# Weight blocks multiplied one at a time into 256 PSUM columns of both row halves

**Trace summary.** The page is one execution under the profiler, slowest core; times in us unless marked ns, Lnnn a source line. Parts: engine busy times, 40 slices in busy tenths (PEclk is TensorE's granted clock), DMA queues, the critical chain, the costliest instruction groups (busy, mean ns, idle before and its releaser), DMA issues.

```text
span 254.9 us, 2419 instructions; the slowest of 8 cores (251.7 to 254.9 us)
## 1 busy us (share of the span) xinstructions
PE 219.0 (86%) x996; PEld 102.6 (40%) x996; DVE 49.3 (19%) x101; ACT 52.3 (21%) x85; POOL 7.6 (3%) x19
## 2 busy tenths in 40 slices
PE   0589999999999999999989798899997777865592
PEld 0564443453365434345867542333332225221130
DVE  0191420567213112410110202200101101000002
ACT  0295100945310352010110400103010020120001
POOL 1000031001000000000000000000000000000000
PEclk9999999999999999999999999999999797999978
DMA  6999999999999999999999999999999999999701
GB/s 115 316 305 368 304 327 356 334 338 341 339 332 350 336 351 342 319 324 346 359 330 315 324 352 348 348 342 350 334 348 329 320 352 343 347 310 351 278 18 41
DMA packets 12887, 80.19 MB, mean 315 GB/s; under 512 B 1862, under 2 KB 2247, under 8 KB 3788
## 3 DMA queue, kind: packets, MB, share of 16 engines
q1 hardware_dynamic: 11196, 77.02, 90.2%
q10 hardware_dynamic: 1680, 3.01, 3.7%
HBM read 79.76 MB, written 0.26 MB: 314 GB/s over the span
## 4 chain that ended last, share of the span: by engine, by line
PE 64%; DMA 27%; DVE 3%; ACT 2%; issue 1%; SPq 0%; DVEq 0%
PE acc L646 25%; DMA raw<-wstream 24%; PE acc L698 11%; PE acc L809 5%; PE acc L766 5%; DMA xt<-x_t 3%; PE acc L837 3%; PE acc L901 2%; PE acc L730 1%; PE acc L754 1%; PE acc L721 1%; PE acc L676 1%; DVE xt L461 1%; PE acc L691 1%; PE acc L786 1%
## 5 line engine op out<-in xcount | busy, mean ns | idle before, releaser
L646 PE MATMUL acc<-raw,hw 128*64 128x512 f32 x160 | 37.0, 616 | 4.6 <-DMA raw<-wstream 4.6
L646 PE MATMUL acc<-raw,xn_own 128*64 128x512 f32 x128 | 29.1, 597 | 0.0
L698 PE MATMUL acc<-xt,raw 128*128 128x512 f32 x64 | 28.2, 595 | 0.0
L901 PE MATMUL acc<-raw,act_t 128*64 128x512 f32 x80 | 20.0, 644 | 9.0 <-DMA raw<-wstream 9.0
L646 PEld LDWEIGHTS acc<-raw,hw 128*64 128x64 f32 x160 | 12.2, 142 | 27.9 <-issue 27.9
L698 PEld LDWEIGHTS acc<-xt,raw 128*128 128x128 f32 x64 | 12.0, 190 | 15.2 <-issue 14.4
L901 PEld LDWEIGHTS acc<-raw,act_t 128*64 128x64 f32 x80 | 6.6, 146 | 20.8 <-issue 20.8
L646 PEld LDWEIGHTS acc<-raw,xn_own 128*64 128x64 f32 x128 | 8.6, 137 | 15.8 <-issue 15.6
L766 PE MATMUL acc<-raw,xt 128*128 128x512 f32 x32 | 14.3, 594 | 0.0
L676 PE MATMUL acc<-ident,xt 128*128 128x128 f32 x32 | 6.4, 393 | 9.0 <-DMA xt<-x_t 9.0
L809 PE MATMUL acc<-sc_scaled,xr 128*128 128x256 f32 x64 | 14.1, 381 | 0.0
(11 more groups left out here) (191 smaller groups left out, 190.4 us busy)
## 6 DMA issues: line engine op xcount, KB each, us to landing
raw<-wstream SPq DMA_DIRECT2D x71, 1024.0 KB, 25.1
xt<-x_t ACTq DMA_DIRECT2D x2, 512.0 KB, 9.5
xt<-x_t SPq DMA_DIRECT2D x2, 512.0 KB, 9.1
raw<-kstream SPq DMA_DIRECT2D x2, 512.0 KB, 13.4
raw<-kstream ACTq DMA_DIRECT2D x2, 512.0 KB, 18.1
gk<-w_gk ACTq DMA_DIRECT2D x1, 256.0 KB, 16.2
bias_raw<-bias_rows SPq DMA_DIRECT2D x2, 128.0 KB, 14.1
swt<-sgu_wt ACTq DMA_DIRECT2D x1, 256.0 KB, 27.9
```

The lines of the kernel that those rows point to most:

```text
L646: mm = pe.matmul(dst[s * T:(s + 1) * T, 0:n], lhs(k), w[s][:, k, :], start=(first and k == 0), stop=(last and k == 3))
L698: mm = pe.matmul(bank[B_K[hd]], w[:, k, :], xt[:, k, :], start=(k == 0), stop=(k == KD - 1))
L901: mm = pe.matmul(bank[B_DOWN][s * T:(s + 1) * T, :], lhs(k), w[s][:, k, :], start=False, stop=False, skip_group_check=True)
```

**Old kernel.**

| what | value |
|---|---|
| time, median of 2 runs | 256.46 us (256.39 to 256.54) |
| the profiled execution | 256.77 us, span of its slowest core 254.9 us |
| spans of the 8 cores | 251.7 to 254.9 us |
| TensorE busy | 219.0 us (86%) |
| VectorE, ScalarE busy | 49.3, 52.3 us |
| DMA | 80.19 MB, mean 315 GB/s |
| of these, 71 weight blocks | 1024 KB each, 25.1 us from issue to landing |
| gate table `gk2` | one transfer, 256.0 KB |
| first issues on the two queues | 0.74 us: `ident` 0.39 us, `par` 0.41 us; x follows at 1.18 |
| chain that ended last | PE 64%, DMA 27%, DVE 3%, ACT 2% |

**Computes.**

```python
xn = rms_norm(h, norm1_w[l])
proj = xn @ w_in[l] + b_in[l]
u, v, q, k, vg, r, g_lr, gate_a, gate_b = jnp.split(proj, split_points, axis=-1)
ya = chunked_sgu(gelu(u), gelu(v), sgu_ln_w[l], sgu_ln_b[l], sgu_w[l], sgu_b[l])
gk = log_sigmoid(g_lr @ w_gk2[l] + b_gk[l]) / GLA_GATE_NORMALIZER
yb = gla(q, k, vg, gk, r, gla_norm_w[l])
merged = sigmoid(gate_a) * (ya @ w_branch_a[l]) + sigmoid(gate_b) * (yb @ w_branch_b[l])
h = h + merged @ w_out[l]
xn2 = rms_norm(h, norm2_w[l])
h = h + (silu(xn2 @ w_ffn_gate[l]) * (xn2 @ w_ffn_up[l])) @ w_ffn_down[l]
return rms_norm(h, final_norm_w)
```

**Patch.** Result columns are laid out anew: a block's columns 0 to 255 go to partitions 0 to 63 and its columns 256 to 511 to partitions 64 to 127, of a 256-column region. One block is then enough for a step; it is waited for, multiplied and released alone. Blocks are streamed in that order. Biases, norm weights and position mixing are laid out to match; 12 dummy matmuls become 8. Gate and up chunks 4 and 5 lie in one bank each, and the partition move goes. The down projection fills two banks, whose square sums and weighing are done one after the other, and the last scaling is shared by VectorE and ScalarE. Each store writes 64 rows in two pieces of 256 columns. The first x transfers are issued ahead of `ident` and `par`; bias rows, `gk2` and the row picks are loaded in smaller form or built from `ident`.

```diff
-            def side_by_side(left, right, dst, lhs, first, last, n=HALF):
-                arrived(pe, *left)
-                arrived(pe, *right)
-                w = [tiles(block_of(*left), 4), tiles(block_of(*right), 4)]
+            def multiply(name, i, dst, lhs, first, last):
+                arrived(pe, name, i)
+                w = tiles(block_of(name, i), 4)
                 for k in range(4):
-                    for s in range(2):
-                        mm = pe.matmul(dst[s * T:(s + 1) * T, 0:n], lhs(k), w[s][:, k, :], ...)
-                mm.then_inc(block_used, 2)
+                    for h in range(2):
+                        mm = pe.matmul(dst[h * T:(h + 1) * T, :], lhs(k), w[:, k, h * DV:(h + 1) * DV], ...)
+                mm.then_inc(block_used, 1)
...
-            def pair_of(left, right, dst, t):
-                for i in range(2):
-                    side_by_side((left, i), (right, i), dst, lambda k: lhs_of(t)(4 * i + k), i == 0, i == 1)
+            def layer(names, b, t):
+                for s, name in enumerate(names):
+                    for i in range(2):
+                        multiply(name, i, region(b, s), lambda k: lhs_of(t)(4 * i + k), i == 0, i == 1)
...
-            down(4, lambda k: act_t4[:, k, :])
-            pe.wait_ge(act_t_ready, 4)
+            down(4, act_t45, 0)
             arrived(pe, "down5")
...
+            sp.dma_start(xt[:, 0:2, :], x_t[:, 0:2, :]).then_inc(xt_landed[0], 16)
             sp.dma_start(ident[:, :], ident_d).then_inc(ident_landed, 16)
-            for n in range(2):
-                sp.dma_start(bias_raw[n * T:(n + 1) * T, :], bias_rows).then_inc(bias_landed, 16)
+            for g in range(4):
+                sp.dma_start(bias_raw[32 * g:32 * g + 2 * N_ROWS, :], bias_rows[0:N_ROWS].rearrange("j (h c) -> (j h) c", h=2)
+                             ).then_inc(bias_landed, 16)
...
-            a.dma_start(gk2[:, :], w_gk2).then_inc(gk2_landed, 16)
+            for n in range(4):
+                a.dma_start(gk2[32 * n:32 * n + LOWRANK, :], w_gk2[32 * n:32 * n + LOWRANK, :]).then_inc(gk2_landed, 16)
-            for n in range(2):
-                a.dma_start(rows[n * T:(n + 1) * T, :], row_pick).then_inc(rows_landed, 16)
...
-            a.activation(sq_junk[:, :], bank[B_DOWN], ACT.Square, accum_out=y_ss).then_inc(y_squared, 1)
+            for s in range(2):
+                a.wait_ge(down_done, s + 1)
+                a.activation(sq_junk[:, s * DV:(s + 1) * DV], bank[B_DOWN[s]][:, 0:DV], ACT.Square, accum_out=y_ss[:, s:s + 1]).then_inc(y_squared, 1)
...
+        def store(eng, h):
+            eng.dma_start(out.rearrange("t (s h c) -> h t s c", s=2, h=2)[h], y[h * T:(h + 1) * T, :].rearrange("t (s c) -> t s c", s=2)
+                          ).then_inc(y_stored, 16)
```

More of the change, by code:

```diff
@@ L48, with group @@
 STORED = [(name, i) for name, n in STREAM if name[0] != "k" for i in range(n)]
[L51 to L64, removed]
+def group(name, count=2):
+    return [(name, i) for i in range(count)]
+ORDER = [("k0", 0), ("k1", 0), ("k2", 0), ("k3", 0), *group("q")]
+for _name in ("u0", "u1", "r0", "r1", "v0", "v1", "ga0", "ga1", "gb0", "gb1", "a0", "a1", "vg0", "vg1", "b0", "b1"):
+    ORDER += group(_name)
+ORDER += [("o", 0), ("o", 2), ("o", 1), ("o", 3)]
+for _name in ("gate0", "gate1", "up0", "up1", "gate2", "gate3", "up2", "up3", "gate4"):
+    ORDER += group(_name)
+ORDER += [("gate5", 0), *group("up4"), ("up5", 0)]
 for _c in range(FFN_CHUNKS - 1):
-    ORDER += [(f"down{_c}", 0), (f"down{_c}", 1)]
+    ORDER += group(f"down{_c}")
 ORDER += [(f"down{FFN_CHUNKS - 1}", 0)]
@@ L159, in build @@
         h_ss, h_sd, h_rstd = small[:, 50:51], small[:, 51:52], small[:, 52:53]
-        y_ss, y_sd, y_rstd = small[:, 53:54], small[:, 54:55], small[:, 55:56]
+        y_ss, y_rstd, y_sd = small[:, 53:55], small[:, 55:56], small[:, 60:61]
         ssum = small[:, 56:60]
@@ L274, in _ @@
                     used(sp, "vg1", 1)
-                    sp.dma_start(fw_row[:, :], finalw.rearrange("(a n) -> a n", a=1)).then_inc(fw_landed, 16)
+                    for h in range(2):
+                        sp.dma_start(fw_row[:, h, :].rearrange("a (s c) -> a s c", s=2), finalw.rearrange("(a s h c) -> h a s c", a=1, s=2, h=2)[h]
+                                     ).then_inc(fw_landed, 16)
             sp.wait_ge(y_scaled, 1)
-            sp.dma_start(out[:, 0:HALF], y[0:T, :]).then_inc(y_stored, 16)
+            sp.wait_ge(y_scaled_act, 1)
+            store(sp, 0)
             sp.wait_ge(y_stored, 32)
@@ L415, in turned @@
                 a.activation(dst, src, ACT.Copy).then_inc(act_t_ready, 1)
[L417 to L431, removed]
@@ L432, in _ @@
-            turned(2, act_t4[:, :, :], bank[7][:, 0:4 * T].rearrange("p (k t) -> p k t", t=T))
-            turned(3, act_t5[:, :, :], bank[6][:, 0:2 * T].rearrange("p (k t) -> p k t", t=T))
+            used(a, "gate1", 1)
+            a.activation(gate[0][:, :], bank[B_GATE[0]], ACT.Silu, scale=h_rstd).then_inc(silu_ready, 1)
+            used(a, "gate3", 1)
+            a.activation(gate[1][:, :], bank[B_GATE[1]], ACT.Silu, scale=h_rstd).then_inc(silu_ready, 1)
+            turned(0, act_t[0][:, :, :, :], by_tokens(bank[7]))
@@ L434, in _ @@
+            used(a, "gate5")
+            a.wait_ge(act_ready, 1)
+            a.activation(gate[0][:, 0:W45], bank[B_GATE45][:, 0:W45], ACT.Silu, scale=h_rstd).then_inc(silu_ready, 1)
+            turned(1, act_t[1][:, :, :, :], by_tokens(bank[6]))
+            turned(2, act_t45[:, :, :, :], bank[7][:, 0:W45].rearrange("p (j s t) -> p j s t", j=3, s=2))
             a.wait_ge(tiny_done, 2)
             a.activation(tiny, h_sd, ACT.Sqrt).then_inc(tiny_done, 1)
-            used(a, f"down{FFN_CHUNKS - 1}")
@@ L440, in _ @@
+            a.wait_ge(y_rstd_ready, 1)
+            a.wait_ge(y_weighed_ready, 2)
+            a.activation(y[:, DV:HALF], y_weighed[:, DV:HALF], ACT.Copy, scale=y_rstd).then_inc(y_scaled_act, 1)
             a.wait_ge(y_scaled, 1)
-            a.dma_start(out[:, HALF:D], y[T:P, :]).then_inc(y_stored, 16)
+            a.wait_ge(y_scaled_act, 1)
+            store(a, 1)
         @block.vector
@@ L450, in _ @@
             ve.wait_ge(par_landed, 16)
+            ve.tensor_tensor(coef[:, :], ident[:, 0:2 * N_ROWS], ident[:, 32:32 + 2 * N_ROWS], ALU.add).then_inc(coef_ready, 1)
+            for n in (2, 3):
+                ve.wait_ge(coef_ready, n - 1)
+                ve.tensor_tensor(coef[:, :], coef[:, :], ident[:, 32 * n:32 * n + 2 * N_ROWS], ALU.add).then_inc(coef_ready, 1)
             for n in range(2):
@@ L619, in _ @@
             ve.tensor_copy(fw_bc[:, :], bank[5]).then_inc(fw_bc_ready, 1)
-            for n, (b, cols_) in enumerate(((B_MIXED4, HALF), (B_MIXED5, LAST_COLS))):
-                ve.wait_ge(shifted, n + 1)
-                ve.wait_ge(act_turned, n + 1)
-                ve.scalar_tensor_tensor(act[n][T:P, 0:cols_], bank[b][T:P, 0:cols_], h_rstd[T:P, :], gate[n][T:P, 0:cols_], ALU.mult, ALU.mult
-                                        ).then_inc(act_ready, 1)
-            ve.wait_ge(y_squared, 1)
-            ve.wait_ge(fw_bc_ready, 1)
-            ve.tensor_tensor(y_weighed[:, :], bank[B_DOWN], fw_bc[:, :], ALU.mult).then_inc(y_weighed_ready, 1)
+            used(ve, "up5")
+            ve.wait_ge(silu_ready, 3)
+            ve.wait_ge(act_turned, 1)
+            ve.scalar_tensor_tensor(act[0][:, 0:W45], bank[B_UP45][:, 0:W45], h_rstd, gate[0][:, 0:W45], ALU.mult, ALU.mult).then_inc(act_ready, 1)
+            for s in range(2):
+                cs = slice(s * DV, (s + 1) * DV)
+                ve.wait_ge(y_squared, s + 1)
+                ve.tensor_tensor(y_weighed[:, cs], bank[B_DOWN[s]][:, 0:DV], fw_bc[:, cs], ALU.mult).then_inc(y_weighed_ready, 1)
             ve.wait_ge(y_sd_ready, 1)
@@ L637, in tiles @@
                 return t.rearrange("p (k n) -> p k n", k=k)
-            def side_by_side(left, right, dst, lhs, first, last, n=HALF):
-                arrived(pe, *left)
-                arrived(pe, *right)
-                w = [tiles(block_of(*left), 4), tiles(block_of(*right), 4)]
+            def multiply(name, i, dst, lhs, first, last):
+                arrived(pe, name, i)
+                w = tiles(block_of(name, i), 4)
                 for k in range(4):
-                    for s in range(2):
-                        mm = pe.matmul(dst[s * T:(s + 1) * T, 0:n], lhs(k), w[s][:, k, :], start=(first and k == 0), stop=(last and k == 3))
-                mm.then_inc(block_used, 2)
+                    for h in range(2):
+                        mm = pe.matmul(dst[h * T:(h + 1) * T, :], lhs(k), w[:, k, h * DV:(h + 1) * DV], start=(first and k == 0), stop=(last and k == 3),
+                                       skip_group_check=True)
+                mm.then_inc(block_used, 1)
@@ L649, in own, with region, add_bias @@
             def own(k0):
                 return lambda k: xn_own[:, k0 + k, :]
-            def bias_pair(dst, row):
```

(155 more changed lines are left out.)

160 lines of the change are left out of this document (69 added, 91 removed).

**Effect.** The edit saved 1.2% of the run time.

The median fell from 256.34 us (10 runs) to 253.12 us (11 runs), ratio 0.9876 with a 95% interval of 0.9851 to 0.9902: 1.2% faster, 3.2 us. Forecast were 252.8 us. One of the 11 runs (262.29 us, with two cores some 9 us longer than the others) counts in the median and not in the ratio, and the ratios of all later runs leave such slow runs out too.

The account below looks back on a forecast made before the run. The prediction took the weight stream as the bound, so only the last landing, the work then left, and norm and store count: 1.1 + 1.4 + 0.8 + 0.4 = 3.7 us, from 256.5 to 252.8 us, range 250.3 to 255.6.

Parts of the forecast that it names:

- clock term: Last down pair: took 5.35 us at granted clock 0.68; half the stretch meets half of that loss, 0.8 us less.
- The kernel is bound by its weight stream: Whole kernel: DMA share 1.01 at 342 GB/s; projections, scores and FFN have slack, so gains there are not paid out.
- the row of 32.93 us: End of the chain of waits: read as one wait for weight blocks until 242.32 us, with matmuls, norm and store behind.
- The last block lands 1.1 us earlier: End of the weight stream: about 0.28 MB less gives 0.8 us, the first x transfer's earlier issue 0.3.
- TensorE's total stays: TensorE matmuls: a pair of blocks costs 3.64 us in the old form, 3.65 in the 256-column form.
- The forecast's way to a slower kernel: Weight loads, twice as often per column, or a lower clock show; TensorE falls behind, stream stalls: 262 us; slower 0.05.
- After the last wait TensorE owes one block and the short chunk instead of a pair and the chunk: Work behind the last wait: 1.8 us less if the left block lands that much earlier; taken as 1.4.
- Norm in halves: Closing norm behind the last matmuls: done in halves, it was to save 0.4 us.

**Why the prediction was close, and where its terms were off.**

The forecast was 252.8 us, a gain of 3.7; measured were 253.12 us and 3.2. The main cause of the gain is one wait: in the down projection TensorE no longer waits for two weight blocks before it multiplies the first, so that it has 2.2 us of work left when the last byte lands and not 4.8 (means over the cores of one execution each). With that wait alone put back into the changed kernel the time was 255.72 us, 2.6 us more.

That the forecast came within 0.5 us is in part luck. In the profiled executions its four terms, 1.1, 1.4, 0.8 and 0.4 us, came out as 0.9, 1.1, 1.5 and -0.2: a clock term that was too small stands against three that were too large.

- *The kernel is bound by its weight stream, and gains ahead of the last stage are not paid out.* Right. The DMA share is 1.00 at 336 GB/s from 64 to 96 us after the change. With the pair's wait put back everywhere but in v and the down projection the kernel took 253.01 us, no more than with single blocks. One reading was wrong without harm: the forecast took the row of 32.93 us before the last pair for a wait. It is the transfer's time from issue to landing; TensorE waited 2.09 us.
- *The last block lands 1.1 us earlier: 0.8 for 0.28 MB less, 0.3 for issuing x first.* About right: 243.4 to 242.5 us. With nearly all bytes and the old order put back into the changed kernel it landed at 243.5, and the average core took 0.8 us longer; the time of the slowest core rose by 0.4 us at most, which is inside its interval.
- *TensorE's total stays, since matmuls of 256 columns cost as much for a block as those of 512.* Right: 219.0 us busy before, 217.9 after, though the weight loads rose from 102.6 to 133.9. The forecast's way to a slower kernel (the added loads show, TensorE falls behind the stream of blocks) did not happen.
- *After the last wait TensorE owes one block and the short chunk instead of a pair and the chunk: 1.4 us.* The direction was right; the term was too large by 0.3. The picture left out that the last chunk's block lands later still, 2.5 us behind the last full one on average. A single block takes 1.95 us, less than that, so after the change only the last block's work is owed; before, at full clock, 3.1 us were owed (core 4), after it 2.0. That is 1.1 us.
- *The old last pair took 5.35 us because of a lower granted clock; half the stretch meets half of that loss: 0.8 us.* The mechanism was there, its picture was off: the loss to the half clock was not halved, it went. Before, six of eight cores ran the last pair in 5.35 to 5.75 us instead of 3.65 (4.43 on the three of them that stood at 0.81); after, none has a dip in its last two blocks. It is the wait that brings it, as far as the traces show: with pairs put back, five of eight cores took 5.0 to 6.6 us, and with that one wait filled by 1.9 us of dummy products no core did. In times this last step was not resolved (ratio 0.9949 against 0.9967, intervals overlapping). How much it is worth depends on where one looks. The work behind the landing fell from 4.8 to 2.2 us in the profiled executions, 1.1 of it at full clock, so about 1.5 us belong to the clock there, the cheaper stretches at 0.81 included. Over all runs, the pair's wait put back cost the average core 2.0 us, of which 1.2 are there at full clock (3.2 us behind the landing instead of 2.0) and 0.8 are left for the clock, the size of the forecast. It cost the slowest core, which sets the time, 2.3 to 2.6 us, which leaves 1.1 to 1.4: there the term was too small.
- *Norm in halves: 0.4 us.* This step failed. From the last matmul to the issue of the store it is 2.23 us before and 2.17 after: the second half's square sum, fold, root, reciprocal and scaling are still a chain, and of these instructions only the square got shorter, from 0.60 us to 0.38. The scaling, 0.49 us on VectorE for 512 columns, is 0.51 on ScalarE for 256 (beside 0.35 on VectorE for the other 256). The stores, now in pieces of 1 KB and not 2, took 0.2 us more to the end, 0.1 of it in the issuing instruction (0.64 us instead of 0.55); no run isolates whether the pieces are the reason. Together a loss of 0.2 us in place of a gain of 0.4. The whole sum is 0.9 + 2.6 - 0.2 = 3.3 us for the average core of the profiled executions, beside 3.2 us of the slowest core in the medians.

The new layout is what makes the single wait pay fully. In the kernel before, with the last full chunk's left block multiplied as soon as it was in and nothing else changed, a block used only half of the array and took 3.4 us; that kernel came to 255.50 us, from 256.36.

**What to carry to other kernels.**

Where a stream of transfers is the bound, only what is owed behind its last byte counts, so look up when the last transfer landed, not when the chain's last wait ended, and make the last steps depend on as little as one transfer each. Splitting a step by transfer must not leave half of the array idle: split the columns inside a block, so that each block feeds both halves. Halving the columns of short instructions brought next to nothing in this closing chain (0.06 us), and the stores' form has to be watched, as they stand behind everything.

**What the runs showed of the hardware.**

**Short waits can cost clock as well as time.** The same pair of blocks takes 3.65 us at a granted clock of 1.00 and 5.35 us at 0.68. In the down stage of the kernels read such stretches stood behind waits of 1.8 to 4.2 us, though not behind every such wait (core 4 before: 2.10 us and no dip; core 2 with the pairs put back: 3.51 us and no dip). The single blocks after the change have waits of up to 1.9 us and no dip, but for one block of core 4 behind a wait of 2.30 us. The Trainium skill, "TensorE: Matmul & The Clock Gate", Part 1: The HAM clock gate, says that the default state is the throttled one and that activity releases it; the traces agree, as the pair behind a wait that was filled with useless products had no dip on any core.

**A third level.** After the change cores 0 to 3 held a granted clock of 0.81 from 165 us on, and a block took 2.33 us instead of 1.95. As blocks land 2.5 us apart, this cost only 0.4 us at the very end. Before, where more was owed there, it cost 1.2 us: core 7, at 0.81 and without a dip, ended its matmuls 4.2 us behind the last landing, core 4, at 1.00, 3.1 us. The Trainium skill, "TensorE: Matmul & The Clock Gate", Part 1, section "Seeing it yourself", tells of a current limiter that takes a whole die to 13/16 of the clock. 13/16 is 0.81, and after the change the four cores of one die stood at that level; but in the kernel before a pair of cores did so by itself, cores 2 and 3, beside cores 0 and 1 of the same die (cores 0 and 2; columns as in the stretches above):

```profile
170.00:200.00 30.00, 28.53 (x134) 9.48 (x130) 2.19 (x3) 3.15 (x4) 0.00 (x0) 1.00 1.01 340
170.00:200.00 30.00, 30.00 (x118) 9.42 (x116) 0.75 (x1) 3.23 (x4) 0.00 (x0) 0.81 0.99 341
```

So the level agrees with the page, and that it is always the whole die does not.

**The stream doesn't end at once.** On core 1 before, the DMA engines' share fell from 0.95 at 239 us to 0.53, 0.23, 0.17 and 0.16 in the four microseconds from 240 on, while the last two blocks were still coming in (they landed at 242.3 and 244.8 us). The Trainium skill, "DMA: Bandwidth & Descriptors", section "Why a DMA increments its semaphore by 16 and not by 1", says that a transfer runs on up to 16 engines that finish independently and has landed only when all have; the trace agrees, since two blocks were still not in while the engines' share stood at 0.16 to 0.23.
